# Hybrid attention layer on eight cores: own queries read from the keys' h, statistics in four 32-column groups, a first modulation in two halves, and 14 stage slots at first

**Profiler page.** The page is one execution under the profiler, slowest core; times in us unless marked ns, Lnnn a source line. Parts: engine busy times, 40 slices in busy tenths (PEclk is TensorE's granted clock), DMA queues, the critical chain, the costliest instruction groups (busy, mean ns, idle before and its releaser), DMA issues.

```text
span 1035.8 us, 11900 instructions; the slowest of 8 cores (1011.1 to 1035.8 us)
## 1 busy us (share of the span) xinstructions
PE 953.7 (92%) x4191; PEld 704.4 (68%) x4191; DVE 727.7 (70%) x824; ACT 495.2 (48%) x677; POOL 37.6 (4%) x49
## 2 busy tenths in 40 slices
PE   6699999999999968999899989979999999999997
PEld 2266666666887757777777667758888667667665
DVE  0245555546567657888788886988998778787887
ACT  4322222234333331144333346768787767676674
POOL 1000000002000040000000011000000000000000
PEclk9899999999888867899899999989999999999999
DMA  9999899435889979899879799959999999999995
GB/s 272 321 281 264 260 267 267 153 99 146 245 243 285 248 230 292 249 297 280 252 234 307 258 289 333 289 216 312 337 325 327 333 318 344 311 335 324 333 331 212
DMA packets 79819, 285.34 MB, mean 275 GB/s; under 512 B 9061, under 2 KB 9317, under 8 KB 78991
## 3 DMA queue, kind: packets, MB, share of 16 engines
q1 hardware_dynamic: 79760, 284.58, 87.5%
HBM read 284.00 MB, written 0.54 MB: 275 GB/s over the span
## 4 chain that ended last, share of the span: by engine, by line
PE 45%; DMA 30%; DVE 11%; issue 7%; ACT 5%; SPq 1%; DVEq 0%; ACTq 0%
DMA stage<-in_weights 28%; PE PS L558 12%; PE PS L560 11%; PE PS L559 11%; DVE wlo L1304 3%; PE PS L608 3%; DMA stage<-in_ada 2%; DVE acc L1317 2%; PE PS L761 2%; PE PS L679 2%; PE PS L660 1%; ACT whi L994 1%; PE PS L847 1%; DMA xk<-in_x_keys 1%; ACT whi_y L994 1%
## 5 line engine op out<-in xcount | busy, mean ns | idle before, releaser
L994 ACT ACTIVATE whi<-stage 128x1024 fp32r<-128x1024 f32 (+1 forms) x183 | 189.7, 1040 | 278.2 <-DMA stage<-in_weights 200.2
L1304 DVE TENSOR_TENSOR wlo<-stage,whi 128x1024 fp32r<-128x1024 f32 (+1 forms) x183 | 218.3, 1200 | 72.1 <-ACT whi L994 62.4
L1317 DVE SCALAR_TENSOR_TENSOR acc<-stage,silu_c,acc 128x1024 f32<-128x1024 f32 x98 | 122.9, 1289 | 22.2 <-DMA stage<-in_ada 21.1
L558 PE MATMUL PS<-hhi,whi 128*128 128x512 f32 x200 | 89.2, 446 | 2.5 <-DVE wlo L1304 2.5
L1304 DVE TENSOR_TENSOR wlo_y<-stage,whi_y 128x1024 fp32r<-128x1024 f32 x63 | 77.1, 1224 | 14.1 <-ACT whi_y L994 11.1
L1304 DVE TENSOR_TENSOR wlo_x<-stage,whi_x 128x1024 fp32r<-128x1024 f32 x63 | 77.1, 1224 | 12.9 <-ACT whi_x L994 9.4
L560 PE MATMUL PS<-hhi,wlo 128*128 128x512 f32 x200 | 80.1, 400 | 0.0
L559 PE MATMUL PS<-hlo,whi 128*128 128x512 f32 x200 | 80.1, 400 | 0.0
L558 PE MATMUL PS<-whi,h2hi 128*128 128x512 f32 x176 | 72.8, 414 | 7.1 <-DVE wlo L1304 5.8
L994 ACT ACTIVATE whi_x<-stage 128x1024 fp32r<-128x1024 f32 x63 | 66.7, 1058 | 16.7 <-DMA stage<-in_weights 11.7
L994 ACT ACTIVATE whi_y<-stage 128x1024 fp32r<-128x1024 f32 x63 | 66.7, 1058 | 16.4 <-DMA stage<-in_weights 12.7
(11 more groups left out here) (379 smaller groups left out, 1861.9 us busy)
## 6 DMA issues: line engine op xcount, KB each, us to landing
stage<-in_weights SPq DMA_DIRECT2D x316, 512.0 KB, 16.9
stage<-in_ada SPq DMA_DIRECT2D x176, 512.0 KB, 6.7
stage<-in_w_first SPq DMA_DIRECT2D x32, 384.0 KB, 7.1
xk<-in_x_keys SPq DMA_DIRECT2D x4, 1024.0 KB, 12.5
stage<-in_w_cmp SPq DMA_DIRECT2D x8, 512.0 KB, 5.5
rel<-line_d SPq DMA_DIRECT2D x8, 256.0 KB, 6.7
xq<-in_x_own_t SPq DMA_DIRECT2D x1, 1024.0 KB, 17.9
x<-in_x_own SPq DMA_DIRECT2D x1, 1024.0 KB, 9.3
```

What stands on the lines that cost most here:

```text
L558: mm(o, s_hi, m_hi, start=start, stop=False)
L994: f(whi[c][:, 0:width(c)], src[:, 0:width(c)], ACT.Copy).then_inc(w_hi, 1)
L1304: v.tensor_tensor(wlo[c][:, 0:n], src[:, 0:n], whi[c][:, 0:n].bitcast(F32), ALU.subtract).then_inc(w_lo, 1)
L1317: v.scalar_tensor_tensor(out=part, in0=w, scalar=silu_c[:, k:k + 1], in1=part, op0=ALU.mult, op1=ALU.add).then_inc(ada_acc, 1)
```

**Timings so far.**

| | before |
|---|---|
| median of 3 runs | 1027.3 us (1026.23 to 1029.11) |
| the profiled execution's own time | 1037.56 us |
| its span (slowest core, core 0) | 1035.8 us |
| median span of cores 0 to 3 and of cores 4 to 7 | 1029.8 us and 1015.4 us |
| PE, DVE, ACT busy, share of the span | 92%, 70%, 48% |
| read from HBM | 284.00 MB, 275 GB/s over the span |
| GB/s in slices 1 to 10 of 40 (25.9 us each) | 272 321 281 264 260 267 267 153 99 146 |
| GB/s in slices 28 to 39 | 312 337 325 327 333 318 344 311 335 324 333 331 |
| granted TensorE clock in slices 10 to 17, tenths | 9 9 8 8 8 6 7 8 |
| chain of waits, share of the span | PE 45%, DMA 30%, DVE 11%, issue 7%, ACT 5% |

**Task.**

```python
def rms_norm(x, gain):
    return x * rsqrt(mean(x * x, axis=-1, keepdims=True) + EPS) * gain
...
mod = (silu(c) @ ada_w + ada_b)                      # c: (1, 2048), ada_w: (2048, 6 * 2048)
sh1, sc1, g1, sh2, sc2, g2 = split(mod, 6)
h = rms_norm(x, norm1_gain) * (1 + sc1) + sh1        # x: (512, 2048), all float32
fq, fk, fv, ff, nq, nk, nv, ng = split(h @ w_in)     # 8 FoX heads, 8 NSA query heads on 2 kv heads
fq, fk, nq = (rms_norm over each head of 128)
o_fox = forgetting_attention(fq, fk, fv, ff, fox_f_bias)      # decay from a cumulative sum, causal
o_nsa = native_sparse_attention(nq, nk, nv, sigmoid(ng), ...) # compressed, selected, window branch
y = concat(rms_norm(o_fox, gain_a), rms_norm(o_nsa, gain_b))
x = x + g1 * (y @ w_out)
h2 = rms_norm(x, norm2_gain) * (1 + sc2) + sh2
x = x + g2 * ((silu(h2 @ ffn_w_gate) * (h2 @ ffn_w_up)) @ ffn_w_down)   # d_ff = 5632
```

**Modification.** The reversed copy of the core's own queries (`xq`, 1 MB) is no longer loaded, squared, scaled and split. The own queries are the last 128 tokens of the keys' h (`ohi`, `olo`), and their order is reversed afterwards, in the four query turns, by a matmul against `flip` in place of a transpose. The squares of x are made in pieces of two k-tiles, by ScalarE and VectorE side by side. Four matmuls of 32 columns each sum them into four groups of partitions, and one more matmul against ones adds the four groups (`ssr`). The modulation of k-tiles 0 and 1 comes in two halves of four `ada` chunks each, and the six key tiles of k-tile 0 stand ahead of the second half. The split chunks of the first pair arrive in the order 2, 3, 0, 1. The region that `xq` had becomes 4 more stage slots, so there are 14 in the first stage and 9 until the first value chunk (`FV0`); each transfer takes the open slot whose last use is oldest. The tables for the bias line come first, the others later.

```diff
...
-    out = [("ada", a) for a in range(BCH)] + [("split", c) for c in range(4)] + [("ada", a) for a in range(BCH, BCH + 4)]
+    out = [("ada", a) for a in range(4)] + [("split", 2)] + [("ada", a) for a in range(4, BCH)]
+    out += [("split", c) for c in (3, 0, 1)] + [("ada", a) for a in range(BCH, BCH + 4)]
...
+NQ = 4
...
+def turn_of(c):
+
+    return (c + 2) % 4 if c < 4 else c
...
-        hqhi, hqlo = at("hqhi", [P, KT, P], F32R, HQ), at("hqlo", [P, KT, P], F32R, HQ + 8192)
-        xq = at("xq", [P, KT, P], F32, HQ + 8192)
+        ohi, olo = hhi[:, :, S0:S], hlo[:, :, S0:S]
...
-        sqx = at("sqx", [P, 2, S], F32, G)
+        sqx = at("sqx", [P, 2, 4, S], F32, HQ)
...
-        stage_at += [RACC, RACC + 4096, G + 12288, RNK, RNK + 4096]
+        stage_at += [RACC, RACC + 4096, G + 12288, RNK, RNK + 4096] + [HQ + 4096 * i for i in range(NQ)]
...
+        def oldest(i):
+
+            open_ = [*RING]
+            if i < first_mid:
+                open_ += EARLY
+            if i < first_fv:
+                open_ += HQS
+            if i >= first_later:
+                open_ += LATE
+            age = {n: (last_in[n], n) if last_in[n] is not None else (first_later - 1 if n in LATE else -1, n) for n in open_}
+            return min(open_, key=lambda n: age[n])
...
+                if slot_of(i) in LATE and before[i] is None:
                     sp.wait_ge(w_used, WO)
+                if slot_of(i) in HQS and before[i] is None:
+                    sp.wait_ge(ssx_pe, 4)
...
+            sp.dma_start(relb[0:NBUCKET, :], A["rel_bias"]).then_inc(line_in, 16)
+            sp.dma_start(onehot[:, :], A["bucket_onehot"]).then_inc(line_in, 16)
+            for i in range(4):
+                sp.dma_start(xk[:, 4 * i:4 * i + 4, :], A["x_keys"][:, 4 * i:4 * i + 4, :]).then_inc(x_in[i], 16)
...
-                if kind == "split" and n == 3:
+                if kind == "split" and n == 7:
...
+            def narrow_ada(k, i):
+
+                if i == 0:
+                    begin(f"first{k}")
+                w = staged(pe, "ada", 4 * k + i)
+                for g in range(4):
+                    last = mm(PS[32 * g:32 * g + 32, use[f"first{k}"][0], 0:2 * P], cz[:, 4 * i + g, :],
+                              w[:, 2 * P * g:2 * P * (g + 1)], start=i == 0, stop=i == 3)
+                last.then_inc(ada_used, 1)
...
-            for n in range(KT + 4):
-                pe.wait_ge(x_sq, n + 1)
-                if n < KT:
-                    last = mm(bank_of("ssx"), ones[:, :], sqx[:, n % 2, :], start=n == 0, stop=n == KT - 1)
-                else:
-                    for i in range(4):
-                        last = mm(bank_of("ssq")[:, 0:P], ones[:, :], sqx[:, n % 2, P * i:P * (i + 1)],
-                                  start=n == KT and i == 0, stop=n == KT + 3 and i == 3)
-                last.then_inc(ssx_pe, 1)
-
...
+            pe.wait_ge(line_in, 2 * 16)
             n = NLINE // 2
             for i in range(2):
                 mm(PS[0:NH, i, 0:n], relb[:, :], onehot[:, n * i:n * (i + 1)], start=True, stop=True).then_inc(line_pe, 1)
-            for pr in range(PAIRS):
+            for n in range(4):
+                pe.wait_ge(x_sq, n + 1)
+                pe.wait_ge(x_sqv, n + 1)
+                for i in range(4):
+                    last = mm(PS[32 * i:32 * i + 32, use["ssx"][0], :], ones[:, 0:32], sqx[:, n % 2, i, :],
+                              start=n == 0, stop=n == 3)
+                last.then_inc(ssx_pe, 1)
+            pe.wait_ge(ssx_sb, 1)
+            mm(begin("ssr"), ones[:, :], asum[:, :], start=True, stop=True).then_inc(ssr_pe, 1)
+
+            def first_sum(n):
+
+                pe.wait_ge(first_sb, n + 1)
+                mod_columns(begin(f"mod{n}"), asum, 2 if n < 2 else 4).then_inc(mod_pe, 1)
+
+            pe.wait_ge(silu_done, 1)
+            for i in range(4):
+                narrow_ada(0, i)
+            first_sum(0)
+            for u in range(6):
+                first_key(0, u)
+            for i in range(4):
+                narrow_ada(1, i)
+            first_sum(1)
+            first_ada(1, 0)
+            first_ada(1, 1)
+            first_key(0, 6)
+            first_key(0, 7)
+            first_value(0, 0)
+            first_ada(1, 2)
+            first_key(0, 8)
+            first_value(0, 1)
+            first_ada(1, 3)
+            first_key(0, 9)
+            first_value(0, 2)
+            first_key(0, 10)
+            first_sum(2)
+            first_key(0, 11)
+            first_value(0, 3)
+            first_ada(2, 0)
+            first_value(0, 4)
+            first_ada(2, 1)
+            first_value(0, 5)
+            for pr in range(1, PAIRS):
...
-                    last = tr(o[:, P * t:P * (t + 1)], q_tok[:, i % 2, P * t:P * (t + 1)], ident[:, :])
+                    last = mm(o[:, P * t:P * (t + 1)], q_tok[:, i % 2, P * t:P * (t + 1)], flip[:, :], start=True, stop=True)
...
-                own(names[0], 2 * (i % 4), c + 1, hqhi, hqlo)
+                own(names[0], 2 * (i % 4), c + 1, ohi, olo)
...
-            for n in range(KT + 4):
+            for n in range(4):
+                act.wait_ge(x_in[n], 16)
...
+                f(sqx[:, n % 2, 0:2, :], xk[:, 4 * n:4 * n + 2, :], ACT.Square).then_inc(x_sq, 1)
...
+            act.wait_ge(ssx_pe, 4)
+            f(asum[:, :], bank_of("ssx"), ACT.Copy).then_inc(ssx_sb, 1)
+            act.wait_ge(ssx_sb, 1)
+            act.sem_inc(bank_free[6], 1)
+            act.wait_ge(ssr_pe, 1)
+            act.wait_ge(consts, 1)
+            f(rb[:, :], bank_of("ssr"), ACT.Ln, bias=eps[:, :], scale=1.0 / (32 * D)).then_inc(bank_free[5], 1)
+            freed(act, "ssr")
             f(rb[:, :], rb[:, :], ACT.Exp, scale=-0.5).then_inc(r_ready, 1)
...
                 act.wait_ge(x_normed, k + 1)
-                for src, high in ((xq, hqhi), (xk, hhi)):
-                    f(high[:, k, :], src[:, k, :], ACT.Identity, bias=mod[:, 0, k:k + 1]).then_inc(h_hi, 1)
...
+                f(hhi[:, k, :], xk[:, k, :], ACT.Identity, bias=mod[:, 0, k:k + 1]).then_inc(h_hi, 1)
...
             first_out(0)
+            hi(2)
             h_high(0)
+            hi(3)
+            first_out(1)
+            hi(0)
             h_high(1)
-            hi(0)
             hi(1)
-            lines_out()
-            hi(2)
-            hi(3)
...
+            for n in range(4):
+                dve.wait_ge(x_in[n], 16)
+                if n >= 2:
+                    dve.wait_ge(ssx_pe, n - 1)
+                v.tensor_tensor(sqx[:, n % 2, 2:4, :], xk[:, 4 * n + 2:4 * n + 4, :], xk[:, 4 * n + 2:4 * n + 4, :], ALU.mult
+                                ).then_inc(x_sqv, 1)
...
-                for src, r in ((xq, rb[:, S:S + P]), (xk, rb[:, 0:S])):
-                    last = v.scalar_tensor_tensor(out=src[:, k, :], in0=src[:, k, :], scalar=mod[:, 1, k:k + 1], in1=r,
-                                                  op0=ALU.mult, op1=ALU.mult)
-                last.then_inc(x_normed, 1)
+                v.scalar_tensor_tensor(out=xk[:, k, :], in0=xk[:, k, :], scalar=mod[:, 1, k:k + 1], in1=rb[:, :],
+                                       op0=ALU.mult, op1=ALU.mult).then_inc(x_normed, 1)
...
-                dve.wait_ge(h_hi, 2 * k + 2)
-                for dst, src, high in ((hqlo, xq, hqhi), (hlo, xk, hhi)):
-                    v.scalar_tensor_tensor(out=dst[:, k, :], in0=src[:, k, :], scalar=mod[:, 0, k:k + 1],
-                                           in1=high[:, k, :].bitcast(F32), op0=ALU.add, op1=ALU.subtract
-                                           ).then_inc(h_lo, 1)
+                dve.wait_ge(h_hi, k + 1)
+                v.scalar_tensor_tensor(out=hlo[:, k, :], in0=xk[:, k, :], scalar=mod[:, 0, k:k + 1],
+                                       in1=hhi[:, k, :].bitcast(F32), op0=ALU.add, op1=ALU.subtract).then_inc(h_lo, 1)
...
             first_modulation(0)
             h_scale(0)
+            lo(2)
+            h_low(0)
+            lo(3)
+            first_modulation(1)
             h_scale(1)
-            h_low(0)
+            lo(0)
             h_low(1)
-            for c in range(4):
-                lo(c)
+            lo(1)
...
-    first = [ada[:, 0:2, 2 * P * b:2 * P * (b + 1)].reshape(BCH, 2, P, CW).transpose(0, 2, 1, 3).reshape(-1, P, CHUNK)
-             for b in range(PAIRS)]
+    first = [ada[:, 0:2, P * k:P * (k + 1)].reshape(4, 4, P, 2 * P).transpose(0, 2, 1, 3).reshape(-1, P, CHUNK)
+             for k in range(2)]
+    first += [ada[:, 0:2, 2 * P * b:2 * P * (b + 1)].reshape(BCH, 2, P, CW).transpose(0, 2, 1, 3).reshape(-1, P, CHUNK)
+              for b in range(1, PAIRS)]
...
-            "x_own_t": np.ascontiguousarray(mine.T.reshape(KT, P, P).transpose(1, 0, 2)),
...
```

(127 more changed lines are left out.)

32 lines of the change are left out of this document (4 added, 28 removed).

**Forecast.** TensorE's statistics and its wait for modulation chunks were taken to bound the start, then transfers, then TensorE again. From 1027.3 us, 14 us for the earlier start and 2 for slots came off, 2 for flips went on: 1013 us, range 1005 to 1022.

**Effect.** New time over old: 0.9845, so faster.

The changed kernel takes 1013.57 us (median of 4 runs, 1010.03 to 1067.19) where the kernel before takes 1026.76 us beside it. The ratio of their undisturbed runs is 0.9845, with a 95% interval of 0.980 to 0.989: faster by 15.9 us, or 11 to 20 us. In some executions, the run of 1067.19 us among them, two or more cores show a lower granted clock and the time is longer, so ratios leave such runs out (where no ratio is given, too few others were left) and spans are compared on cores 4 to 7, which had none of it in either profile.

What follows compares the result with a forecast made beforehand.

Steps and rivals of the forecast that it cites:

- a start 14 us earlier: Start of the next pair of k-tiles: near 61 us instead of 75.5 us, leaving 14 us, expected kept to the end.
- The first key matmul was to come near 30 us, 23 us earlier: First stage: after x, statistics and 2.5 MB of chunks (about 8 us), this matmul comes near 30 us, from 53.29 us.
- x landed at 19.4 us as forecast (19): Start: x sets the statistics step, its last piece issued near 2.7 us, taking up to 16.5 us, landing near 19 us.
- the statistics' tail: Start, after x lands: squares, sum, logarithm and exponential add about 5 us.
- Transfers were to set the next dates: After k-tile 0's six tiles: loads at 320 GB/s date the next work, about 12 MB, then near 18 MB.
- the twelfth modulation chunk near 43 us: After k-tile 0's six tiles: TensorE needs chunks up to this one, about 12 MB in all, near 43 us.
- the next pair of k-tiles near 61 us: Second pair: near 18 MB at 320 GB/s lets it begin near 61 us, against 75.5 us before.
- the statistics as the bound of the start: Start of the kernel before: TensorE spends 16.68 + 3.79 us on two statistics, then waits 10.91 us for modulation chunks.
- TensorE was to be the limit again, and the shift to be kept: From the next pair on: TensorE limits, later stages start or free slots by its progress, so 14 us stay.
- The four extra slots until the values were to save 1 to 3 us: Stages until the values: four more transfer slots save 1 to 3 us, entered in the sum as 2 us.
- the reversal of the queries to cost TensorE 2 us: Query turns: the flips cost TensorE about 2 us.
- The other side, a lower granted clock: Middle: longer stretch at clock 0.6 to 0.8 eats the gain, 1028 us; within 0.3% had 0.07, slower 0.04.

**Why the prediction was right, and which of its steps were not.**

The prediction said 1013 us, by a start 14 us earlier that is kept to the end. Measured were 1013.57 us and a first stage 12.2 us shorter. The sum came out, but the largest part of it comes from a piece that the prediction gave no price, so that the number fits so well is in part luck. Its path from the dates of the transfers to a shift that is kept is sound in outline. The first stage is measured by a mark: the start of the last sum of a first modulation (a row of eight one-column matmuls near its end, with the same work behind it in every kernel), median of the eight cores.

**The main cause is the bias line, not the parts that the change is named after.** In the kernel before, two small matmuls for the bias line (1.2 us) and two copies (1.0 us) stood between the modulation and the first splits. ScalarE waited 7.8 us for them with the rounding of two weight chunks behind it. With nothing changed in the kernel before but the line and its tables moved ahead of the statistics and the other tables loaded later, the last first-modulation sum came at 193.1 us in place of 200.0 us: 7.0 of the 12.2 us. About 1 us of it is that three other tables (0.28 MB) are no longer loaded ahead of the last awaited modulation chunks, which came 1 us earlier. Two kernels with the same first stage had this sum at 186.4 and 187.8 us, so 7.0 us is far beyond what executions differ by. The time fell with it, at a ratio of 0.9942 (0.9897 to 0.9988). The reverse, the changed kernel with its line late, was not run, so it isn't shown that the line would cost as much there. Rungs from kernels that differ in one part or one group of parts give the rest:

| kernel | last first-modulation sum | step |
|---|---|---|
| before | 200.0 us | |
| before, with the bias line early | 193.1 us | 7.0 us |
| the changed kernel with modulation in one piece, statistics on 128 columns, 10 slots, and 1 MB loaded for nothing (six cores) | 192.0 us | 1.0 us |
| the same without that megabyte | 188.8 us | 3.2 us |
| the changed kernel | 187.8 us | 1.0 us |

(Steps are differences of unrounded marks.) The 3.2 us stand for the copy of the own queries that is no longer loaded, the second cause. The first step of 1.0 us lies between two kernels that load about the same bytes, one of them without the own queries' statistics, scaling and splits; the last 1.0 us is all that halves, narrow statistics and slots give together in the first stage once the megabyte is gone. Neither of the two is larger than the 1.4 us by which executions differ, so they are hints and not prices. The last two steps can also be taken in the other order: with the megabyte still loaded the three parts gave 2.8 us (192.0 to 189.2 us), and then the megabyte 1.4 us. Only their sum, 4.2 us, is free of the order.

**The first key matmul was to come near 30 us, 23 us earlier.** It came at 32.7 us, 20.4 us earlier. x landed at 19.4 us as forecast (19); the statistics' tail took 6.1 us (to 25.5 us) where 5 had been said, and three serial steps followed that the forecast left out: the matmuls of the first modulation chunks, their sum with its copy, and scale and splits. But the date of the first key matmul is a poor measure of the gain: with the modulation in one piece again it came 12 us later, at 44.4 us, and the mark only 1.5 us later.

**Transfers were to set the next dates: the twelfth modulation chunk near 43 us, the next pair of k-tiles near 61 us.** The chunk was awaited until 44.6 us (core 1). This step held, and it is what kept the forecast from claiming the 23 us. The date of the next pair did not: its first matmul started at 64.8 us on core 1, and in the 20 us before 60 us TensorE was busy for 18.9 us, so its own work and not the 18 MB of transfers set that date. In the kernel before that pair started at 77.8 us (75.5 had been said, with no room for the stretch at half the clock). So the shift there was 13 us, and 14 us had been said. A megabyte is worth 3.2 us in the first stage where halves, narrow statistics and slots are undone, and 1.4 us in the changed kernel, where it is at the limit of what the marks tell.

**The step that failed: the statistics as the bound of the start.** The prediction began with TensorE's 16.68 and 3.79 us of statistics and the wait for chunks behind them, and left out the bias line that stands between the chunks and the first key matmul, which is worth most of the 7.0 us. With the keys' statistics made as before in the changed kernel, the mark was 187.2 us against 187.8 us: no loss. The first key matmul came 0.9 us later, and the wait for chunks until 44.6 us covers it. The page "TensorE: Matmul & The Clock Gate" of the Trainium skill, in "Why this matters for your kernels", says that matmuls of few columns, each put in its own group of 32 output partitions, run at the same time. This trace agrees: four of the ada matmuls took 1.00 us together, and one of 128 columns took 1.04 us (16.68 us for 16). The new statistics' own four took 1.97 us, behind a wait. The narrow statistics were a true saving at a place that did not bind.

**From there TensorE was to be the limit again, and the shift to be kept.** Right. The period of a pair is 22.2 us in both kernels. On cores 4 to 7 the stretch from the mark to the end took 816.2 us before (199.2 to 1015.4) and 815.5 us after (187.8 to 1003.3).

**The four extra slots until the values were to save 1 to 3 us, and the reversal of the queries to cost TensorE 2 us.** No saving by the slots was found. With the slots open in the first stage alone the ratio is 0.9856 (0.9835 to 0.9877), against 0.9845 with them. They brought the stretch to the rel transfers 3.7 us forward, and the stretch behind gave it back; by which wait was not shown. In the first stage their absence cost 1.4 us, no more than executions differ by. The reversal matmuls took 3.9 us of TensorE on core 1 where the transposes had taken 2.4 us: 1.5 us more.

**The other side, a lower granted clock, did not come.** The mean granted clock of cores 4 to 7 was 0.970 before and 0.974 after. The clock in fact helped: after a wait of TensorE it was granted 0.50 (1.2 GHz) for 4 us in the kernel before, and that stretch is gone.

Left open is whether the time fell by more than the first stage did. 15.9 us is the timed difference and 12.2 us the mark's, and the interval (11 to 20 us) holds both.

**What to carry to other kernels.**

Look in the stretch before the bound stage for an engine that waits long for something small: here ScalarE waited 7.8 us for 1.2 us of matmuls whose result is needed near 350 us, by the transfers of the position bias, and what stood behind it in ScalarE's order waited as well, the transfer slots included. Move such side work, and tables that nothing needs yet, to where the engine or the queue has room. And don't price a faster start by the date of its first useful instruction: follow it to a mark inside the bound stage, and compare kernels there, where steps of 2 us and more can be read that the total time hides.

**What the runs showed of the hardware.**

One wait cost more than itself. The two matmuls and two copies of the bias line are 2.2 us of work, and moving them and the tables brought 7.0 us: 4.9 us at the first key matmul, and 2.1 us behind it. The first key matmuls behind the idle time ran at half the granted clock (0.50 in 54 to 58 us, each of 512 columns 0.43 us after the last and not 0.23 us); some 12 of them, 0.20 us longer each, make 2.4 us as an estimate, enough for the 2.1 us. The page "TensorE: Matmul & The Clock Gate" of the Trainium skill, in "What's actually happening", says that an idle TensorE falls to 1.2 GHz; the trace agrees with its 0.50. The changed kernel still pays some of it: at its first key matmuls (32.6 to 38 us, core 5) the granted clock was 0.54.
